# Two of three gated additions to x moved from the vector engine to GpSimd in a Fourier-mixing and feed-forward block

### What is the reference?

```python
def fourier_mix(h, w_out):
    b, n, d = h.shape
    hg = h.astype(jnp.float32).reshape(b, n, FNO_GROUPS, d // FNO_GROUPS)
    f = jnp.fft.fftn(hg, axes=(1, 3), norm='ortho').real
    return f.reshape(b, n, d).astype(h.dtype) @ w_out
...
mod_x = (silu_c @ w_ada[i] + b_ada[i])[:, None, :]
sh1, sc1, ga1, sh2, sc2, ga2 = jnp.split(mod_x, N_ADA, axis=-1)
hx = _modulate(x, g_norm_mix[i], sh1, sc1)
ox = fourier_mix(hx, fno_w_out[j])
x = x + ga1 * ox
x = x + ga2 * _sq_relu_mlp(_modulate(x, g_norm_ffn[i], sh2, sc2), w_ffn_in[i], w_ffn_out[i])
return _rmsnorm(x, g_final)
```

### What does the change do?

The addition `xres += gated` for column blocks 0 and 1 is now issued by GpSimd, which waits for the gate product of the block (`gate_times`) and raises `x_updated`. The vector engine keeps the gate product of all three blocks and the addition of block 2 (`d == DB - 2`; `DB` is 4).

```diff
@@ -451,6 +451,11 @@
                 if i == 0:
                     pool.wait_ge(chan_sum, 2 * GROUPS)
                 else:
+                    for d in range(DB - 2):
+                        cols = slice(COLS * d, COLS * (d + 1))
+                        pool.wait_ge(gate_times, d + 1)
+                        nc.gpsimd.tensor_tensor(xres[:, :, cols], xres[:, :, cols], gated[:, :, :],
+                                                ALU.add).then_inc(x_updated, 1)
                     pool.wait_ge(col_sum, 2)
                 nc.gpsimd.memset(acc[:, :], 0.0).then_inc(acc_zero, 1)
                 pool.wait_ge(acc_zero, i + 1)
@@ -976,9 +981,10 @@
                 nc.vector.tensor_tensor(gated[:, :, :], gated[:, :, :],
                                         gate[:, cols].unsqueeze(1).to_broadcast([P, TT, COLS]),
                                         ALU.mult).then_inc(gate_times, 1)
-                dve.wait_ge(gate_times, d + 1)
-                nc.vector.tensor_tensor(xres[:, :, cols], xres[:, :, cols], gated[:, :, :],
-                                        ALU.add).then_inc(x_updated, 1)
+                if d == DB - 2:
+                    dve.wait_ge(gate_times, d + 1)
+                    nc.vector.tensor_tensor(xres[:, :, cols], xres[:, :, cols], gated[:, :, :],
+                                            ALU.add).then_inc(x_updated, 1)
```

### What did one profiled run look like?

One profiled execution on the slowest core, in us unless ns is written; L12 is line 12 of the kernel. 1 busy time (PEld: TensorE's weight loads), 2 busy tenths in 40 slices (PEclk: granted clock), 3 DMA queues, 4 the chain that ended last, 5 costly groups with the idle time before them and its releaser, 6 DMA issues.

```text
span 1646.2 us, 18364 instructions
## 1 busy us (share of the span) xinstructions
PE 1604.5 (97%) x7009; PEld 1235.0 (75%) x7009; DVE 1266.1 (77%) x1168; ACT 545.5 (33%) x659; POOL 16.8 (1%) x30
## 2 busy tenths in 40 slices
PE   6899999999999999999999999999999999999997
PEld 5653333788888888888888888888888888888875
DVE  6748997658888888886868686767777777777878
ACT  5410002453333333333333333333333333333332
POOL 0000000100000000000000000000000000000000
PEclk9989999999999999999999999999999999999998
DMA  9999987924444444433333333333333333223252
GB/s 351 370 383 353 408 336 303 380 66 151 156 151 156 154 160 148 140 111 100 104 102 102 102 102 102 102 102 102 102 102 102 102 102 102 102 102 102 105 202 103
DMA packets 96970, 272.64 MB, mean 166 GB/s; under 512 B 4332, under 2 KB 5660, under 8 KB 85020
## 3 DMA queue, kind: packets, MB, share of 16 engines
q1 hardware_dynamic: 93664, 249.91, 42.1%
q0 software_dynamic: 3120, 22.07, 3.7%
q10 hardware_dynamic: 144, 0.07, 0.0%
HBM read 263.64 MB, written 8.39 MB: 165 GB/s over the span
## 4 chain that ended last, share of the span: by engine, by line
PE 95%; DVE 2%; DMA 1%; ACT 1%; issue 0%; SPq 0%; DVEq 0%; ACTq 0%
PE banks L1310 16%; PE banks L1311 16%; PE banks L1312 16%; PE banks L1616 12%; PE banks L1618 12%; PE banks L1620 12%; PE banks L1442 4%; PE banks L1453 3%; PE banks L1463 2%; DMA raw<-in_w_ada 1%; PE banks L1537 1%; PE banks L1328 1%; PE banks L1445 1%; DMA xres<-in_x 0%; PE banks L1428 0%; DVE wlast L1224 0%
## 5 line engine op out<-in xcount | busy, mean ns | idle before, releaser
L1149 DVE TENSOR_TENSOR stp<-raw,stp 128x1024 fp32r<-128x1024 f32 x330 | 402.1, 1223 | 155.5 <-ACT stp L690 153.0
L690 ACT ACTIVATE stp<-raw 128x1024 fp32r<-128x1024 f32 x330 | 343.2, 1054 | 521.4 <-PE banks L1312 231.3
L1310 PE MATMUL banks<-acts,stp 128*128 128x512 f32 x1024 | 400.0, 391 | 0.0
L1311 PE MATMUL banks<-acts,stp 128*128 128x512 f32 x1024 | 398.8, 389 | 0.0
L1312 PE MATMUL banks<-acts,stp 128*128 128x512 f32 x1024 | 398.7, 389 | 0.0
L1616 PE MATMUL banks<-stp,hid 128*128 128x512 f32 x840 | 327.0, 389 | 0.0
L1620 PE MATMUL banks<-stp,hid 128*128 128x512 f32 x840 | 327.0, 389 | 0.0
L1618 PE MATMUL banks<-stp,hid 128*128 128x512 f32 x840 | 327.0, 389 | 0.0
L1170 DVE TENSOR_TENSOR dacc<-dacc,banks 128x1024 f32<-128x1024 f32 x202 | 245.5, 1216 | 14.3 <-PE banks L1620 14.3
L1312 PEld LDWEIGHTS banks<-acts,stp 128*128 128x128 f32 x1024 | 192.3, 188 | 40.0
L1310 PEld LDWEIGHTS banks<-acts,stp 128*128 128x128 f32 x1024 | 192.5, 188 | 39.5 <-DVE stp L1149 0.2
(11 more groups left out here) (190 smaller groups left out, 1226.1 us busy)
## 6 DMA issues: line engine op xcount, KB each, us to landing
raw<-in_w_ada SPq DMA_DIRECT2D x80, 1024.0 KB, 8.0
raw<-in_w_ffn_in SPq DMA_DIRECT2D x64, 1024.0 KB, 7.3
raw<-in_w_ffn_out SPq DMA_DIRECT2D x64, 1024.0 KB, 5.1
mixw<-in_w_mix SPq DMA_DIRECT2D x16, 1024.0 KB, 10.2
gate_w<-in_w_ada POOLq DMA_DIRECT2D x16, 1024.0 KB, 5.2
xres<-in_x SPq DMA_DIRECT2D x4, 1024.0 KB, 9.3
xmix_d<-xres POOLq DMA_DIRECT2D x4, 1024.0 KB, 12.6
xmix<-xmix_d SPq DMA_DIRECT2D x4, 1024.0 KB, 7.8
```

The costliest lines, as they stand in the source:

```text
L690: nc.scalar.activation(stp[:, slot, 0, :, :], source.rearrange("p (a n) -> p a n", a=2), ACT.Copy).then_inc(w_hi, 1)
L1149: nc.vector.tensor_tensor(stp[:, slot, 1, :, :], source.rearrange("p (a n) -> p a n", a=2), stp[:, slot, 0, :, :].bitcast(F32), ALU.subtra ...
L1310: nc.tensor.matmul(bank, w_hi_ap, m_hi, start=first, stop=False)
L1311: nc.tensor.matmul(bank, w_hi_ap, m_lo, start=False, stop=False)
```

### How fast was the old version?

| what | value |
|---|---|
| median of 3 runs | 1643.12 us (1642.82 to 1646.63) |
| profiled execution, its own time | 1648.16 us |
| its span in the profile | 1646.2 us |
| PE busy | 1604.5 us (97%) |
| DVE busy | 1266.1 us (77%) |
| ACT busy | 545.5 us (33%) |
| GpSimd (POOL) busy | 16.8 us (1%) |
| chain that ended last | PE 95%, DVE 2%, DMA 1%, ACT 1% |

### What was expected?

The prediction took TensorE to bound the kernel where the change acts. The 4.58 us taken off the vector engine lay off the path that sets the end, so the sum was 0 us: 1643.1 us, between 1640.5 and 1646.5 us.

### What happened to the run time?

The kernel needs nearly the same time, 0.18% more.

| | median | runs |
|---|---|---|
| before | 1644.01 us (1642.26 to 1648.84) | 20 |
| after | 1647.36 us (1644.6 to 1652.09) | 20 |

The ratio after to before is 1.0018, with a 95% interval of 1.001 to 1.0026: the change made the kernel some 3 us slower (0.0018 x 1644 us). Of the 4.3 us between forecast and result, 0.9 us is the kernel before itself: its median is 1644.01 us over 20 runs, against 1643.12 us over the three known then. From 1643.12 us, the measured ratio would have ended inside the range; it is the forecast of no change that missed.

The account below looks back on a forecast made before the run.

Parts of the forecast that it names:

- TensorE bounds this stretch: From 200 to 250 us TensorE is busy all 50.00 us at full clock; the vector engine, busy 48.78 us, runs ahead.
- GpSimd has time for its additions: Each takes 3.6 to 5.4 us; before ScalarE's copy at 211.07 us the first has some 14 us, the second longer.
- How much the two engines hamper each other: Even a vector engine standing still during both GpSimd additions loses 7 to 11 us; unit 10's sums can bear 10.5 us.
- what the vector engine's lateness may cost: Unit 10's weight sums, tightest near the change, have 5.94 us to spare; with 4.58 us saved, 10.5 us; cost 0 us.

### Why the prediction of no change was wrong

**The main cause.** GpSimd's addition held up the vector engine longer than the addition had cost there, and the vector engine had less time to lose than the prediction counted. Taking two additions of 2.29 us off it saved 4.58 us; each GpSimd addition stretched one of its weight sums from 1.23 to 5.41 us, 8.4 us in two. It came out 3.8 us later, not 4.58 us earlier. This shows in its busy time, 1266.1 us before and 1269.8 us after with two operations fewer. TensorE then waited 0.95 and 1.43 us for loads of the last rows of the adaptive weights (SCALE2). The median rose from 1644.01 to 1647.36 us, ratio 1.0018. With GpSimd's additions cut to one column each, the stretch and the wait went, and the kernel took 1644.29 us, ratio 1.0006 (0.9994 to 1.0018); with GpSimd doing each addition twice it took 1655.33 us, ratio 1.006.

**TensorE bounds this stretch: right.** It is busy all 50.00 us from 200 to 250 us before and after.

**GpSimd has time for its additions: right.** It estimated 3.6 to 5.4 us for one; the two took 5.41 and 5.42 us, the upper end. ScalarE's next copy into `gated` started at 205.10 us, long after the first addition's end at 196.12 us. That copy waited for TensorE, as before.

**How much the two engines hamper each other: inside the bound.** The prediction let the vector engine stand still for 7 to 11 us during both additions; it lost 8.4 us. The rows read as if it stood until the addition was over: the stretched sum begins at 191.80 us and ends at 197.21 us, 1.09 us behind GpSimd's end at 196.12 us. Here the Trainium skill bears on it: "SBUF — State Buffer", section "Who interferes with whom", says that a vector instruction with two SBUF inputs contends with a GpSimd instruction that reads SBUF, and that this contention is an exclusive lock. The trace agrees: the stretched sum, both of whose inputs lie in SBUF, took 5.41 us against 1.23 us.

**The step that failed: what the vector engine's lateness may cost.** The prediction said that the weight sums of unit 10 (of the mixer's 16 units) were the tightest thing that TensorE takes from the vector engine near the change, with 5.94 us to spare. With the 4.58 us saved, 10.5 us of stall could then be borne, and the change would cost nothing. The slack itself was sized well: with 9.2 us of extra additions on the vector engine alone, TensorE waited 3.25 us at unit 10. But the prediction looked only at what TensorE takes from it directly. There is a second path: the vector engine's update of block 2, ScalarE's squares of it, the split of the first feed-forward weights behind these in ScalarE's order, the raw buffers that the split sets free, and the load of the last SCALE2 rows into them. In the profiles the split was done 4.06 us later after the change, and TensorE waited 2.38 us (0.95 + 1.43) for these rows; so I estimate that this path had only some 1.7 us to spare (4.06 - 2.38, if the loads took as long in both), not the 5.94 us of unit 10. With ScalarE's splits moved ahead of those squares, and the vector engine still stalled 5.41 us twice, the time was that of before: 1644.1 us, ratio 1.0 (0.9989 to 1.001). That shows the path, though the new order wasn't tried on the kernel before. And with 9.2 us of extra additions on the vector engine and none on GpSimd, TensorE waited 2.46 and 1.14 us for these rows on top of unit 10, and the time rose to 1653.03 us, ratio 1.0052: lateness of the vector engine alone is enough.

**The step that turned 2.38 us of waiting into more.** Both profiles run alike from the vector engine's addition of the shift vector (at 122.00 us before, 116.04 us after) to the first gate product, so that addition is taken as the zero of time. From it to the first feed-forward product it takes 181.00 us before and 185.55 us after, 4.55 us more. The wait for the rows is 2.38 us of it. The rest is mostly slower matmuls behind the wait: the last row's took 1.94 us, against 0.93 us before (2.78 us for three), the sum's 1.65 against 1.04 us, the 24 matmuls that turn (transpose) the tokens 5.49 against 4.58 us, together 2.5 us; the later wait for the norm is 0.57 us shorter (1.36 against 1.93 us). The granted clock was lower there. First two windows of the profile before, then those of the same work after (stretch, length, busy time of PE, weight loads, DVE, ACT and POOL; then the clock):

```profile
290.80:293.40 2.60, 2.60 (x25) 0.81 (x28) 1.71 (x3) 1.93 (x5) 0.00 (x0) 1.00 0.63 199
...
298.76:303.00 4.24, 4.24 (x24) 4.24 (x25) 1.68 (x4) 2.69 (x4) 1.07 (x3) 0.62 1.01 322
```

```profile
284.85:291.00 6.15, 3.77 (x25) 0.71 (x28) 3.83 (x4) 1.93 (x5) 0.00 (x0) 0.83 1.00 409
...
296.45:301.60 5.15, 5.15 (x25) 5.15 (x25) 1.69 (x4) 2.70 (x4) 1.66 (x4) 0.50 1.02 421
```

Over the rows the clock was full before and 0.83 after (0.50 in the last row alone, 289.36 to 291.00 us), and over the turns of tokens 0.62 before and 0.50 after; 0.50 is the lower of the two levels, 1.2 GHz of 2.4 GHz. Ahead of the last row TensorE had stood idle for 0.95 and 1.43 us, ahead of the turns for 1.36 us; in the profile before, it stood idle once, 1.93 us ahead of the turns.

**What stays open.** The profiles put the whole change at 6.2 us from that addition to the end (1646.2 - 122.00 = 1524.2 us before, 1646.4 - 116.04 = 1530.4 us after), the medians at 3.35 us. Of the 6.2 us, 4.55 us lie ahead of the first feed-forward product; the part behind it took 1343.1 to 1344.8 us in all six profiles, and what moves it wasn't followed. Of the kernel before, one execution was profiled, and it started late. The late start doesn't seem to bear on the stretch ahead of that product: the kernel with one-column additions and the one with the splits moved ahead, whose shift vectors were added at 117.33 and 118.11 us, took 181.08 and 180.92 us for it, as the 181.00 us before. How the start and the slack vary over the other executions, whose times run from 1642.26 to 1648.84 us, wasn't seen.

### What carries over to other kernels?

Moving work from the vector engine to GpSimd is to be priced by what the vector engine does meanwhile: here 4.58 us of additions saved came back as 8.4 us of stalls. An engine's slack is the smallest over all that waits for it, also through other engines, the order in their queues, and the buffers that they free for loads; a check of the one direct consumer misses that. When a bounding engine is kept waiting for a moment, look at the granted clock behind the wait as well: here it cost about as much again.

### What did the runs show of the hardware?

- Not all of a full addition's 5.41 us held up the vector engine. The addition at 190.71 us began 0.17 us behind the begin of a 1.22 us weight sum, and this sum wasn't stretched; only the next was. An addition of four elements per partition, begun at the same point, took 1.11 us. So about 1.05 us (191.76 - 190.71, up to the end of the sum in front) was either GpSimd's wait for the sum under way or a start-up of its own; the runs don't tell these apart. What is left, some 4.4 us, is an estimate of the addition itself. The Trainium skill, "GPSIMD Engine Reference", section "Elementwise — side-by-side cycle accounting", gives 4497 ns for an f32 addition of 2048 elements, which is close to this estimate.
- Two GpSimd additions in a row, begun at 191.54 and 197.03 us, let one vector operation end between them (the stretched weight sum, at 192.62 + 5.41 = 198.03 us) and then held up the next: two products that take 4.80 us together elsewhere took 9.05 us.
